# One step of a hybrid decoder layer: sample rows in four column groups, gates by tanh, two buffers in the expert stage

### What is the reference?

```python
z = h @ w_in                      # h: normed rows; w_in: 1024 x 9744
...                               # z is split into qa, ka, va, ra, alr, qb, kb, vb, gza, gzb
o_a = rms_norm(o_a, gla_gn_g...)  # o_a: linear attention with gated decay
o_a = o_a * jax.nn.silu(ra)
...                               # o_b: three groups of dilated attention
merged = sigmoid(gza) * (o_a @ w_branch_a) + sigmoid(gzb) * (o_b @ w_branch_b)
x = x + g1 * (merged @ w_out)
h2 = rms_norm(x, norm2_g) * (1 + sc2) + sh2
q = h2 @ w_q                      # 8 heads; the best 16 of 128*128 experts each: e, gate
a = gelu(einsum('td,thkd->thk', h2, u[e]))
x = x + g2 * einsum('thk,thkd->td', gate * a, v[e])
y = rms_norm(x, final_g)
```

### What does the change do?

Three things.

1. **Projection.** `hT` is padded from 8 to 32 sample columns, zeroed by DVE at the start. The sample tile of a step no longer takes 8 products of 464 columns. Its columns are split into four groups of 116, each with its own copy of the 32 rows as stationary operand, and written to PSUM partitions 0, 32, 64 and 96 on: 32 products of 32 x 116 (L412). ACT copies 128 x 116 and issues four small stores (L391) in place of one.
2. **Gates by hyperbolic tangent.** sigmoid(x) = (1 + tanh(x/2)) / 2. In the mixers ACT makes one tanh, DVE one step (tanh + 1) * ra; the half goes into the gain `gn` once. In the route DVE's reciprocal L1388 is gone, and L1407, L1408 are (tanh + 1) * branch, with the half in the x1 step. In the experts gelu loses the limit, the addition and the reciprocal: five DVE steps per eight dot products in place of eight.
3. **Experts.** Two buffers `ex_h` (even and odd tiles) and two accumulators, `ex_acc` and `ex_bc0`, which held the sample rows' sums before. PE waits for the tail of the tile before the last, and `ex_h` of a tile is loaded as soon as the dot products of the tile before the last are done. All loops over tiles are written in pairs.

Core of the diff:

```diff
-        hT = f.sb("hT", [P, KD, ROWS])
+        hT = f.sb("hT", [P, KD, SEQ + SPAD])
...
+                        nc.scalar.copy(zst[u][:, TILES, 0:WQ], pz[TILES % NBK][:, 0:WQ]).then_inc(evac, 1)
...
-                        act.dma_start(k.z[SEQ:ROWS, cols], zst[u][0:NS, TILES, :]).then_inc(zout[u], 16)
+                        for g in range(QUAD):
+                            part = bass.ds(j * (U * W) + u * W + g * WQ, WQ)
+                            act.dma_start(k.z[SEQ:ROWS, part], zst[u][SPAD * g:SPAD * g + NS, TILES, 0:WQ]).then_inc(zout[u], 16)
...
+                        for c in range(KD):
+                            for g in range(QUAD):
+                                last = nc.tensor.matmul(pz[TILES % NBK][SPAD * g:SPAD * (g + 1), 0:WQ], hT[:, c, SEQ:SEQ + SPAD], w[u][:, c, g * WQ:(g + 1) * WQ],
+                                                        start=(c == 0), stop=(c == KD - 1))
+                        last.then_inc(prod, 1)
...
-                    nc.scalar.activation(er[:, :], ra, ACT.Exp, scale=-1.0).then_inc(s["ra_exp"], 1)
-                    act.wait_ge(s["ra_exp"], i + 1)
-                    nc.scalar.activation(er[:, :], er[:, :], ACT.Copy, bias=1.0).then_inc(s["silu_e"], 1)
+                    nc.scalar.activation(er[:, :], ra, ACT.Tanh, scale=0.5).then_inc(s["silu_e"], 1)
...
-                    link(nc.vector.reciprocal(er[:, :], er[:, :]))
-                    link(nc.vector.tensor_tensor(er[:, :], er[:, :], ra, ALU.mult))
+                    link(nc.vector.scalar_tensor_tensor(out=er[:, :], in0=er[:, :], scalar=1.0, in1=ra, op0=ALU.add, op1=ALU.mult))
...
-                    step(nc.vector.tensor_tensor(gz[0:R, 0:D], Gf[0:R, 2 * 512:4 * 512], gz[0:R, 0:D], ALU.mult))
+                    step(nc.vector.scalar_tensor_tensor(out=gz[0:R, 0:D], in0=gz[0:R, 0:D], scalar=1.0, in1=Gf[0:R, 2 * 512:4 * 512], op0=ALU.add, op1=ALU.mult))
...
-                    if R_next:
-                        sigmoids(i + 1, R_next)
...
-    return nc.vector.tensor_scalar(u, u, -50.0, None, ALU.max)
...
+        accs = [acc, bc[0]]
...
+                def load_h2(i, b):
+                    if isinstance(i, int) and i == 1:
+                        sp.wait_ge(s["bc"], NS)
+                    at_least(sp, p["dots_done"], early(sp, (i - 1) * (PH * NSLOT)))
+                    sp.dma_start(h2s[b][:, :], k.h2[bass.ds(early(sp, i * P), P), :]).then_inc(h2_l[b], 16)
...
+                def tile(i, j, t):
+                    acc = accs[t]
+                    pe.wait_ge(p["acc_t"], i if not isinstance(i, int) else 1)
```

More of the change, by code:

```diff
@@ L61, in early, with pairs_of_tiles @@
     return value
+def pairs_of_tiles(eng, body):
+    body(0, 0, 0)
+    body(1, 0, 1)
+    with eng.Fori(1, TILES // 2) as j:
+        for b in range(2):
+            body(2 * j + b, j, b)
 def first_then_loop(eng, n, body):
@@ L367, in step @@
                     for u in range(U):
-                        at_least(act, zout[u], 32 * j)
-                        for t in range(T1):
-                            R = NS if t == TILES else P
+                        at_least(act, zout[u], 80 * j)
+                        for t in range(TILES):
                             act.wait_ge(prod, j * (U * T1) + u * T1 + t + 1)
-                            nc.scalar.copy(zst[u][0:R, t, :], pz[t % NBK][0:R, 0:W]).then_inc(evac, 1)
+                            nc.scalar.copy(zst[u][:, t, :], pz[t % NBK][:, 0:W]).then_inc(evac, 1)
+                        act.wait_ge(prod, j * (U * T1) + u * T1 + T1)
+                        nc.scalar.copy(zst[u][:, TILES, 0:WQ], pz[TILES % NBK][:, 0:WQ]).then_inc(evac, 1)
                         act.wait_ge(evac, j * (U * T1) + (u + 1) * T1)
@@ L385, in step @@
                         pe.wait_ge(w_l[u], 16 * j + 16)
-                        for t in range(T1):
-                            R = NS if t == TILES else P
+                        for t in range(TILES):
                             at_least(pe, evac, j * (U * T1) + u * T1 + t + 1 - NBK)
                             for c in range(KD):
-                                last = nc.tensor.matmul(pz[t % NBK][0:R, 0:W], hT[:, c, t * P:t * P + R], w[u][:, c, :],
+                                last = nc.tensor.matmul(pz[t % NBK][:, 0:W], hT[:, c, t * P:t * P + P], w[u][:, c, :],
                                                         start=(c == 0), stop=(c == KD - 1))
                             last.then_inc(prod, 1)
+                        at_least(pe, evac, j * (U * T1) + u * T1 + T1 - NBK)
+                        for c in range(KD):
[3 more added lines that the diff above has]
+                        last.then_inc(prod, 1)
                         nc.tensor.wait_ge(prod, j * (U * T1) + (u + 1) * T1)
@@ L1463, in experts @@
         g2m, fg = f.sb("ex_g2", [P, 2, D]), f.sb("ex_fg", [P, D])
-        h2, x1, junk, y = f.sb("ex_h2", [P, D]), f.sb("ex_x1", [P, D]), f.sb("ex_junk", [P, D]), f.sb("ex_y", [P, D])
+        h2s = [f.sb(f"ex_h2{b}", [P, D]) for b in range(2)]
+        h2 = h2s[1]
+        x1, junk, y = f.sb("ex_x1", [P, D]), f.sb("ex_junk", [P, D]), f.sb("ex_y", [P, D])
         idx = [f.sb(f"ex_idx{b}", [P, NSLOT], U32) for b in range(2)]
@@ L1484, in experts @@
                                            "y_out", "summed", "staged", "dots_done")}
+        h2_l = [k.sem(f"ep_h2_loaded{b}") for b in range(2)]
         with nc.Block() as block:
@@ L1577, in _ @@
                     last.then_inc(p["summed"], 1)
+                pairs_of_tiles(pe, tile)
             @block.scalar
@@ L1613, in tile @@
                         head(i, h)
-                first_then_loop(act, TILES, tile)
+                pairs_of_tiles(act, tile)
                 tail(TILES - 1)
```

98 lines of the change are left out of this document (45 added, 53 removed).

### What does the profiler show before the change?

One profiled execution on the slowest core, in us unless ns is written; L12 is line 12 of the kernel. 1 busy time (PEld: TensorE's weight loads), 2 busy tenths in 40 slices (PEclk: granted clock), 3 DMA queues, 4 the chain that ended last, 5 costly groups with the idle time before them and its releaser, 6 DMA issues. The chain is left out here.

```text
span 6133.5 us, 40603 instructions
## 1 busy us (share of the span) xinstructions
PE 4663.3 (76%) x11996; PEld 2183.4 (36%) x12036; DVE 2572.5 (42%) x5885; ACT 917.9 (15%) x1968; POOL 1151.7 (19%) x1104
## 2 busy tenths in 40 slices
PE   6999999986677767877746767767677776767677
PEld 2444444434454444333312323323233332323223
DVE  2000000004333335599994445445454554545454
ACT  1000000002222220121110111111111111111111
POOL 0000000000000000000003434434343433434342
PEclk8999999997776776888877888888888888888888
DMA  6143344452101113311008989989898998989897
GB/s 245 50 147 128 140 146 140 141 198 93 52 29 39 47 54 151 127 44 44 24 3 333 399 348 410 399 357 400 356 403 352 403 396 361 402 356 401 356 398 318
DMA packets 246731, 1409.19 MB, mean 230 GB/s; under 512 B 23291, under 2 KB 75171, under 8 KB 109796
## 3 DMA queue, kind: packets, MB, share of 16 engines
q0 software_dynamic: 148896, 1083.11, 43.4%
q1 hardware_dynamic: 72118, 272.53, 12.6%
q10 hardware_dynamic: 25664, 52.88, 2.2%
HBM read 1341.66 MB, written 159.08 MB: 245 GB/s over the span
## 5 line engine op out<-in xcount | busy, mean ns | idle before, releaser
L1573 PE MATMUL ex_acc<-ex_UV,ex_diag 128*128 128x512 f32 x4096 | 2013.8, 655 | 619.5 <-ACT ex_diag L1598 619.5
L1660 DVE CUSTOM_DVE_ANT_0 ex_UV<-ex_UV,ex_h 128x1024 f32<-128x1024 f32 x1024 | 1194.8, 1222 | 1285.7 <-DMA ex_UV<-in_peer_uv,ex_idx 1253.6
L1573 PEld LDWEIGHTS ex_acc<-ex_UV,ex_diag 128*128 128x128 f32 x4096 | 854.1, 211 | 1778.3 <-issue 1042.2
L1530 POOL DMA_INDIRECT ex_UV<-in_peer_uv,ex_idx x1024 | 1116.4, 1090 | 1712.9 <-PE ex_acc L1573 1421.0
L390 PE MATMUL z_ps<-win,hT 128*128 128x464 f32 x3024 | 1188.0, 554 | 15.4 <-ACT z_stage L372 10.3
L390 PEld LDWEIGHTS z_ps<-win,hT 128*128 128x128 f32 x3024 | 538.8, 179 | 663.8 <-issue 648.5
L720 DVE TENSOR_SCALAR mx_xb<-mx_O,mx_ab 128x128 f32<-128x128 f32 x32 | 9.0, 345 | 1234.0 <-PE mx_O L533 1234.0
L1593 ACT ACTIVATE ex_u<-ex_u 128x8 f32<-128x8 f32 x128 | 26.7, 208 | 2231.3 <-DVE ex_u L1442 2231.3
L1518 POOL DMA_INDIRECT ex_UV<-in_peer_uv,ex_idxT x8 | 7.6, 952 | 1857.7 <-DVE ex_idxT L1627 1855.6
L1598 ACT ACTIVATE ex_diag<-misc,ex_w 128x128 f32<-128x128 f32 x1024 | 313.0, 388 | 148.3 <-DVE ex_w L1672 148.3
L372 ACT COPY z_stage<-z_ps 128x464 f32<-128x464 f32 x189 | 102.6, 544 | 1101.1 <-PE z_ps L390 1076.5
(11 more groups left out here) (331 smaller groups left out, 3487.3 us busy)
## 6 DMA issues: line engine op xcount, KB each, us to landing
out_kv_w_sample<-in_cache_kv_w SPq DMA_DIRECT2D x8, 8188.0 KB, 41.4
win<-in_w_in SPq DMA_DIRECT2D x21, 1856.0 KB, 10.1
z_scratch<-z_stage ACTq DMA_DIRECT2D x21, 1856.0 KB
ada<-in_ada_w SPq DMA_DIRECT2D x12, 2048.0 KB, 7.9
ex_UV<-in_peer_uv,ex_idx POOLq DMA_INDIRECT x1024, 8.4
out_kv_w_sample<-in_cache_kv_w SPq DMA_DIRECT2D x8, 2044.0 KB, 16.9
mx_zg<-z_scratch SPq DMA_DIRECT2D x8, 1544.0 KB, 7.2
mx_zq<-z_scratch SPq DMA_DIRECT2D x8, 1536.0 KB, 10.0
```

The source lines that it names most:

```text
L1530: pool.indirect_dma_start(out=UV[n][:, :], out_offset=None, in_=uv_dram, in_offset=bass.IndirectOffsetOnAxis(ap=idx[b][:, n:n + 1], axis=0 ...
L1573: last = nc.tensor.matmul(acc[:, b, :], dg[:, n, :], V[n][:, b * 512:(b + 1) * 512], start=False, stop=False)
L1660: nc.vector.tensor_tensor_reduce(out=U[n], in0=U[n], in1=h2[:, :], scale=1.0, scalar=0.0, op0=ALU.mult, op1=ALU.add, accum_out=a[:, n:n + ...
```

### What were the times without the change?

| | before |
|---|---|
| median of 3 runs | 6146.63 us (6146.6 to 6148.28) |
| the profiled execution | 6135.23 us, of it span 6133.5 us |
| PE / DVE / ACT / POOL busy | 4663.3 / 2572.5 / 917.9 / 1151.7 us |
| mean granted clock of PE | 0.855 |
| moved by DMA | 1409.19 MB, 230 GB/s over the span |
| the gathers (queue q0) | 1083.11 MB, 43.4% of 16 engines' span |

### What was predicted before the run?

Bounds differ by stage: PE in the projection, PE/DVE waits in the route, gathers in the experts. Gains 72 + 51 + 0 + 66 + 130 = 319 us gave 5828 us against the 6146.6 median; range 5750 to 5925.

### Did it help?

Change in run time: -6.3%.

The changed kernel takes 5763.98 us (median of 4 runs, 5753.58 to 5768.66) against 6147.45 for the kernel before: ratio 0.937, 95% interval 0.936 to 0.939, so 383 us faster where 319 were forecast. The profiled execution of the changed kernel took 5768.66 us, its span is 5766.5; between the two profiled spans lie 367 us. The other 16 us are the choice of execution: the one of before stands 11.4 us under the median that the forecast went by, that of after 4.7 above its own.

A forecast was written before the change was run, and what follows sets the result against it.

The forecast's parts named there:

- gains about as summed: Whole kernel: all four stage gains arrive about as added up, 5828 us, own range 5765 to 5870; chance 0.72.
- Projection, 72 forecast: Projection's sample tile: four column groups side by side cut 6.24 us to 2.8, 21 times: 72 us, ends 45 and 98.
- the 0.16 us of overhead for each round of four: Projection block: 0.16 us beyond streaming, paid by each of 16 rounds, making the dearer block 4.1 us.
- third rival: Projection: narrow matmuls drain one by one, 0.379 us per record, block 24.3 us, total 6279 us; chance 0.03.
- Mixers, 51: Prompt mixers: dropping the reciprocal moves PE's first scores up 6.4 us in each of eight tiles: 51 us.
- Route, 66: Route: without the reciprocal PE's wait for the merge shrinks by 61 us, plus 6 from PE's clock; range 33 to 66.
- Experts, 130: Experts: two accumulators close the 19.5 us loss of transfer time at each of seven tile boundaries: 130 us.
- since the gathers are the bound, 0: Experts: the shorter gelu, three steps of about 0.17 us fewer per eight slots, gains 0, at most 10 us.
- The tail's 6.6 us: Experts: L1680 to L1688 hold DVE 6.6 us without dot products, so buffers may return later; POOL's buffers bridge 45 us.
- the rival of a gap that only halves: Experts, tile beginnings: gathers still pause for the tail, 65 of the 130 us stay, total 5893 us; chance 0.09.
- groups that don't overlap: Projection: column groups run one after another, block 6.2 us, no gain, total 5900 us; chance 0.14, including 0.04 for 6020.
- Further table loads: ACT: tanh needs further table loads, so the change doesn't do what it says; given next to nothing.

### Why was the prediction right?

The time, 5764, lies in the range, 64 us below the forecast: 48 by the stages and 16 by the choice of execution, which is chance. It stands 1 us under the 5765 to 5870 given for gains about as summed; the 5870 is more than either of its terms gives (5861 and 5855). Point by point:

- **Projection, 72 forecast, 90 measured.** The mechanism held, the block was too dear: 2.8 us taken, 1.79 measured and 0.33 of wait for ACT, against 6.24 and 0.30. That is 4.42 us a step, 93 in all, and the stall on ACT gave 5 back (11.6 in place of 6.5). The term that failed is the 0.16 us of overhead for each round of four, taken from L573; the block has 0.24 us in all. A record does carry such a surplus, 0.263 us against 0.097 of streaming, but it lies under the records that follow. The prediction says itself, under its third rival, that the pitch counts and not the length of a record, and takes the term from a length. The Trainium skill's figure ("TensorE: Matmul & The Clock Gate", Part 3), from which I had estimated 2.0 us, was nearer: 6.24 / 1.79 is 3.5, and 3.1 with the waits. The Trainium skill's rule in the same part, that weight loads overlap running products only where the row group differs, isn't borne out here: 64 loads of 0.110 us that share all rows lie within 1.79 us.
- **Mixers, 51 and 55; sample mixers 0.** The next thing late is ACT's table load, as said. The mixers' own spread of 14 us is not in this difference, as the first tile takes 35.6 us in both profiles. The sample mixers, from PE's first product in them to the route, take 160.2 us before and 159.5 now.
- **Route, 66 and 61.** PE's wait fell by 58.8 us (81.9 to 23.1), the turn of the merged rows from 1.97 to about 1.1 us in five tiles, and DVE now waits for PE, as said.
- **Experts, 130 and 161.** The 130 for accumulator and load held: 135.3 us with the old gelu, 125 by the medians with the new. The step that failed is "since the gathers are the bound, 0" for the gelu. The DMA share between the boundaries was mostly 0.96 to 1.00 in windows of 50 us, and I took this for full. Three steps fewer on DVE gave 25 to 43 us, which is 0.20 to 0.34 us per half head (eight slots), and raised the rate by 1%. My reading is that the loop from a gather over dot product, gelu, weight and PE back to a free buffer was still the limit for a per cent or two; no run shows that apart from DVE's own shorter work. Why a shortening of some 0.6 us in the chain comes through at that share wasn't settled.
- **The tail's 6.6 us** did not make a new gap: no window after the first is below 0.95, so the rival of a gap that only halves did not happen.
- **The 16 us of the median** weren't forecast: I carried the offset of one execution over to all.

Of the rivals, groups that don't overlap did not happen, but the run with one quarter shows that they would have cost 99 us, near the 93 that the block's 6.2 us would give; with group-by-group order 73. The drain of narrow products (0.379 us each) was far off: the records are 0.263 us long and follow each other at 1.79 / 64 = 0.028. Further table loads did not come: ACT makes 116 in both profiles.

### What carries over to other kernels?

Products with few stationary columns (32 here) gain nearly the number of quarters in speed, 1.9 with two and 3.5 with four, if consecutive ones go to different PSUM quarters; the order of the loops decides it, so put the groups innermost. A DMA share of 0.99 is not yet the bound: where buffers come back through a chain over several engines, price a shorter chain by the share that is missing between gaps, over the whole stage. And undo the parts in pairs, but judge a pair by medians: by one execution each the early load was worth 22 us with one accumulator and 3 with two, by the medians 12 and 12.

### What was not expected of the hardware?

The mixers begin with a tile at PE's lower clock, 1.2 GHz, and when it rises differs between runs of the same code. The windows of the changed kernel, whose stage begins at 1288.7, and of the one with small stores from POOL, where it begins at 1279.5; the granted clock is the third number from the end:

```profile
1290.00:1310.00 20.00, 5.93 (x26) 4.87 (x25) 9.68 (x20) 9.56 (x13) 0.00 (x0) 0.51 1.02 388
1310.00:1330.00 20.00, 15.87 (x66) 7.83 (x66) 11.27 (x23) 5.88 (x14) 0.00 (x0) 1.00 0.35 122
```

```profile
1290.00:1310.00 20.00, 12.49 (x30) 6.40 (x30) 8.67 (x16) 3.83 (x7) 0.00 (x0) 0.50 0.87 316
1310.00:1330.00 20.00, 18.34 (x48) 9.11 (x46) 6.80 (x15) 5.63 (x14) 0.00 (x0) 0.50 0.00 0
```

The same first tile reaches L802 35.6 us after the stage's first product in the one and 46.8 in the other, and the later tiles keep the distance. All profiles with the new mixers fall into three groups: 35.6 us for the first tile and 1015 to 1016 for the stage, 43 and 1021, 46.8 and 1027 to 1029. So the first tile accounts for the mixers' spread, and for part of the spread of some 15 us between runs; what sets the moment wasn't tried. The second surprise is that four stores of 3.7 KB each can hold ACT's queue for 29 us, and that the same stores from POOL hold nothing up (2.28 us for the four). That the copies of the other queue are what holds them is not shown.
